# A first block's opening: modulation tiles used and turned as they land, the context loaded behind them and normed in the dense stage

## The diff under test

The context's transfer is moved behind the four modulation tiles and behind the `kv` tile, which is issued as soon as tile 1 has been used; the table of constants follows the context. TensorE multiplies each modulation tile and turns its result before it goes on to the next, with the sums and the spread of `x` in between. VectorE multiplies `x` by its row factor in the first stage, without gain or shift; in the dense stage it applies gain and shift in one instruction per chunk. The context's squares are taken on ScalarE at the start of the dense stage, and the rest of its norm is a lane that steps between the dense units from unit 1 on.

```diff
@@ -662,6 +662,54 @@
         self.pe, self.act, self.dve = norm.pe_sums, norm.act_sums, norm.dve_sums
+class Modulate(Side):
+    def __init__(self, norm, gain, shift):
+        self.norm, self.gain, self.shift = norm, gain, shift
+    def pe(self, pe):
+        yield
+    act = pe
+    def dve(self, dve):
+        norm = self.norm
+        for k in range(norm.kc):
+            at = norm.out[:, k, 0:norm.tokens]
+            norm.core.nc.vector.tensor_scalar(at, at, self.gain(k), self.shift(k), ALU.mult, ALU.add).then_inc(norm.s["shifted"].sem, norm.s["shifted"].add(1))
+        yield
+    def ready(self, pe, k):
+        pe.wait_ge(self.norm.s["shifted"].sem, self.norm.s["shifted"].at(k + 1))
+class SquaresLanded(Side):
+    def __init__(self, norm, landed, tables):
+        self.norm, self.landed, self.tables = norm, landed, tables
+    def pe(self, pe):
+        yield
+    def act(self, act):
+        norm = self.norm
+        self.landed(act)
+        for k in range(norm.kc):
+            norm.core.nc.scalar.activation(norm.squares[:, k, 0:norm.tokens], norm.x[:, k, 0:norm.tokens],
+                                           ACT.Square).then_inc(norm.s["squared"].sem, norm.s["squared"].add(1))
+        yield
+    def dve(self, dve):
+        self.landed(dve)
+        self.tables(dve)
+        yield
+    def ready(self, pe, k):
+        pass
 class NormRest(Side):
@@ -1435,14 +1483,15 @@
     silu_c = core.work[:, 1536:1792].rearrange("p (k m) -> p k m", k=KC)
     rows_a = flat[4][:, 0:4 * SLOT_COLS].rearrange("p (i c) -> p i c", i=4)
     rows_b = flat[3][:, 3072:4096].rearrange("p (i c) -> p i c", i=2)
-    norm_x = Norm(core, 0, x, KC, SEQ, S6[:, :, 0:SEQ], h, gain(0), D, shift=shift(0, 0), square="act")
-    norm_c = Norm(core, 1, ctx_x, KC, CTX, S5[:, :, 0:CTX], hc, gain(8), D, shift=shift(0, 1), square="act", banks=(0, 2, 7),
+    norm_x = Norm(core, 0, x, KC, SEQ, S6[:, :, 0:SEQ], h, None, D, square="act")
+    norm_c = Norm(core, 1, ctx_x, KC, CTX, S5[:, :, 0:CTX], hc, gain(8), D, shift=shift(0, 1), square="ahead", banks=(6, 7, 6),
                   keep=core.small[:, 0:0], root_at=37)
     norm_c.keep = core.work[:, 0:CTX]
-    pairs = [(core.common[:, :], dram["common"]), (p1, dram["p1"]), (x, dram["x"]), (ctx_x, dram["ctx"])]
+    pairs = [(core.common[:, :], dram["common"]), (p1, dram["p1"]), (x, dram["x"])]
     loaded = lambda engine, n: engine.wait_ge(core.loaded.sem, core.loaded.at(16 * n))
     norm_x.x_ready = lambda act, k: None
-    sums = [NormSums(norm_x), NormSums(norm_c)]
+    at_context, at_tables = core.side[5]["step"], core.tables
+    landed_at = {}
     core.weight_limit = core.expert_tile + SLOTS - 1
     with core.stage() as block:
         @block.sync
@@ -1450,60 +1499,79 @@
             for dst, src in pairs:
                 sp.dma_start(dst, src).then_inc(core.loaded.sem, core.loaded.add(16))
             core.issue_weights(sp, 0)
-            sp.dma_start(core.area[:, 0:width], dram["first"]).then_inc(core.tables.sem, core.tables.add(16))
+            core.issue_weights(sp, 2)
+            landed_at["context"] = at_context.at(at_context.add(16))
+            sp.dma_start(ctx_x, dram["ctx"]).then_inc(at_context.sem, 16)
+            landed_at["tables"] = at_tables.at(at_tables.add(16))
+            sp.dma_start(core.area[:, 0:width], dram["first"]).then_inc(at_tables.sem, 16)
             core.done = 4
             core.issue_weights(sp, 4)
-            sp.wait_ge(core.tables.sem, core.tables.at(16))
         @block.tensor
         def _(pe):
-            loaded(pe, 4)
-            for side in sums:
-                for _ in side.steps("pe", pe):
-                    pass
-            pe.wait_ge(core.ada["silu"].sem, core.ada["silu"].at(1))
-            for i in range(4):
+            def modulation(i):
                 core.weight_ready(pe, i)
                 w = core.ring_tile(i)
                 for k in range(KC):
                     j = 32 * (k % 4)
-                    mm = nc.tensor.matmul(core.bank[3 + i][j:j + 32, :], silu_c[:, k, :], w[:, k, :], start=k < 4, stop=k >= 4)
+                    mm = nc.tensor.matmul(core.bank[3 + i % 3][j:j + 32, :], silu_c[:, k, :], w[:, k, :], start=k < 4, stop=k >= 4)
                 mm.then_inc(core.weight_used.sem, 1)
-            for i in range(4):
+            def turn(i):
                 pe.wait_ge(core.ada["rows"].sem, core.ada["rows"].at(i + 1))
                 for c in range(4):
                     j = 4 * i + c
                     mm = nc.tensor.matmul(core.bank[1][:, 2 * j:2 * j + 2], rows_a[:, i, c * P:(c + 1) * P], core.c("common", "pick16")[:, 0:2],
                                           start=True, stop=True)
-            mm.then_inc(core.ada["turned"].sem, core.ada["turned"].add(1))
+                return mm
+            loaded(pe, 3)
+            of_x = norm_x.pe_sums(pe)
+            next(of_x)
+            pe.wait_ge(core.ada["silu"].sem, core.ada["silu"].at(1))
+            modulation(0)
+            next(of_x)
+            turn(0)
+            modulation(1)
+            next(norm_x.pe_spread(pe))
+            turn(1)
+            modulation(2)
+            turn(2)
+            modulation(3)
+            turn(3).then_inc(core.ada["turned"].sem, core.ada["turned"].add(1))
         @block.scalar
         def _(act):
-            loaded(act, 4)
+            def rows(i):
+                act.wait_ge(core.weight_used.sem, i + 1)
+                nc.scalar.copy(rows_a[:, i, :], core.bank[3 + i % 3][:, :]).then_inc(core.ada["rows"].sem, core.ada["rows"].add(1))
+            loaded(act, 3)
             act.wait_ge(core.ada["cleared"].sem, core.ada["cleared"].at(1))
             nc.scalar.activation(silu_c[:, :, 0:2], cols("cc", 0, 16).rearrange("p (k j) -> p k j", j=2),
                                  ACT.Silu).then_inc(core.ada["silu"].sem, core.ada["silu"].add(1))
-            for side in sums:
-                for _ in side.steps("act", act):
-                    pass
+            of_x = norm_x.act_sums(act)
+            next(of_x)
+            next(of_x)
             for i in range(4):
-                act.wait_ge(core.weight_used.sem, i + 1)
-                nc.scalar.copy(rows_a[:, i, :], core.bank[3 + i][:, :]).then_inc(core.ada["rows"].sem, core.ada["rows"].add(1))
+                rows(i)
         @block.vector
         def _(dve):
             for e, at in core.eps.items():
                 nc.vector.memset(at, e)
             nc.vector.memset(core.work[:, 1536:1792], 0.0).then_inc(core.ada["cleared"].sem, core.ada["cleared"].add(1))
-            loaded(dve, 4)
+            loaded(dve, 3)
             nc.vector.tensor_scalar(core.sinks, cols("sink", 0, 16), 8.0, None, ALU.mult)
-            for side in sums:
-                for _ in side.steps("dve", dve):
-                    pass
+            of_x = norm_x.dve_sums(dve)
+            next(of_x)
+            next(of_x)
+            dve.wait_ge(norm_x.s["spread"].sem, norm_x.s["spread"].at(1))
+            for k in range(KC):
+                nc.vector.tensor_tensor(h[:, k, :], x[:, k, :], norm_x.spread, ALU.mult)
             step = Chain(dve, core.dve_step)
             dve.wait_ge(core.ada["turned"].sem, core.ada["turned"].at(1))
@@ -1567,9 +1635,12 @@
     for i, tile in enumerate(tiles):
         jobs += [tile] + ([(f"ada{4 + i}", ada_groups(i))] if i < 8 else [])
     jobs.append(("gb", units_of(of_h, SEQ, gate_of(gb, 8, va_read))))
-    rest = [NormRest(norm_x), NormRest(norm_c)]
-    stage = DenseStage(core, jobs, banks=range(5), before=rest, loads=[(ws, dram["w_spatial"]), (bsB, dram["b_spatial"].partition_broadcast(P))])
-    stage.ready = {0: [rest[0].ready], 6: [rest[1].ready]}
+    until = lambda engine, count, name: engine.wait_ge(count.sem, landed_at[name])
+    modulate = Modulate(norm_x, gain(0), shift(0, 0))
+    squares_c = SquaresLanded(norm_c, lambda engine: until(engine, at_context, "context"), lambda engine: until(engine, at_tables, "tables"))
+    stage = DenseStage(core, jobs, banks=range(5), before=[modulate, squares_c], loads=[(ws, dram["w_spatial"]), (bsB, dram["b_spatial"].partition_broadcast(P))])
+    stage.ready = {0: [modulate.ready], 6: [norm_c.ready]}
+    stage.transfers = lambda sp: until(sp, at_tables, "tables")
     rot = core.c("common", "rot16")
     rope_k = Rope(core, 2, kT, 2, SEQ, rot, cos, sin, (6, 7), core.work[:, 0:512], first=lambda pe, c: stage.wait_evicted(pe, "kv", c))
     swap_k = Exchange(core, 4, kT, kS, 2, SEQ, (6, 7), lambda pe, c: pe.wait_ge(rope_k.s["step"].sem, rope_k.s["step"].at(2 * c + 2)))
@@ -1590,7 +1661,7 @@
                          lambda dve, g: stage.wait_evicted(dve, f"u{g // 4}", g % 4), lambda dve, t: stage.wait_evicted(dve, "va1", t))
     at = {stage.first[f"ada{4 + i}"] + 1: i for i in range(8)}
     ada = AdaTurn(core, lambda i: rows_b[:, i % 2, :], core.bank[5], at, lambda pe, i: stage.wait_evicted(pe, f"ada{4 + i}", 0), len(stage.units))
```

(2 more changed lines are left out.)

## The program it belongs to

```python
def first_block(...):                        # the parts that the change touches
    ada = silu(c) @ w_ada + b_ada            # w_ada is 1024 x 6144; likewise for c_ctx
    shift, scale = ada[0:1024], ada[1024:2048]
    h  = rmsnorm(x,   norm1_g) * (1 + scale)     + shift       # 512 x 1024
    hc = rmsnorm(ctx, norm1_g) * (1 + scale_ctx) + shift_ctx   # 256 x 1024
    k, v, q, ... = h @ w_in                  # k and v of the context come from hc
    ...
```

## Baseline

| | before |
|---|---|
| median of 3 runs | 3789.33 us (3788.1 to 3790.58) |
| the profiled execution's own time | 3793.01 us |
| its span in the profile | 3791.2 us |
| TensorE matmul busy in the span | 3515.1 us (93%) |
| VectorE, ScalarE busy | 1254.6 us (33%), 667.7 us (18%) |
| mean granted TensorE clock | 0.979 of full |

### Its profile

The page is one execution under the profiler, slowest core; times in us unless marked ns, Lnnn a source line. Parts: engine busy times, 40 slices in busy tenths (PEclk is TensorE's granted clock), DMA queues, the critical chain, the costliest instruction groups (busy, mean ns, idle before and its releaser), DMA issues. The chain is left out here.

```text
span 3791.2 us, 56148 instructions
## 1 busy us (share of the span) xinstructions
PE 3515.1 (93%) x24756; PEld 2331.1 (61%) x24756; DVE 1254.6 (33%) x2682; ACT 667.7 (18%) x1477; POOL 77.6 (2%) x128
## 2 busy tenths in 40 slices
PE   7999999898888889889888899999999999999997
PEld 5444678533323333247677787788888855887766
DVE  1211356310111101133666312325532623544344
ACT  2011550200000000013343114112100001101232
POOL 0000000000000000000222000000000000000000
PEclk8999999899999999999899999999999999999999
DMA  5333101799999999950000210222222111221110
GB/s 222 129 133 111 45 3 66 281 428 428 428 428 425 423 425 425 428 230 7 3 4 4 85 56 23 78 81 72 85 89 89 67 67 45 89 84 39 53 62 23
DMA packets 125843, 593.74 MB, mean 157 GB/s; under 512 B 7296, under 2 KB 37632, under 8 KB 99232
## 3 DMA queue, kind: packets, MB, share of 16 engines
q1 hardware_dynamic: 125600, 590.14, 39.0%
HBM read 588.02 MB, written 2.10 MB: 156 GB/s over the span
## 5 line engine op out<-in xcount | busy, mean ns | idle before, releaser
L393 PE MATMUL banks<-slabs,ring 128*128 128x264 f32 (+3 forms) x2504 | 743.3, 455 | 5.4 <-PEq L323 2.5
L2581 PE MATMUL banks<-slabs,ring 128*128 128x256 f32 (+1 forms) x3080 | 678.9, 381 | 0.0
L2581 PEld LDWEIGHTS banks<-slabs,ring 128*128 128x128 f32 x3080 | 583.7, 190 | 90.8 <-issue 7.0
L393 PEld LDWEIGHTS banks<-slabs,ring 128*128 128x128 f32 (+1 forms) x2504 | 471.2, 191 | 247.5 <-issue 185.5
L1920 PE MATMUL banks<-ring,slabs 128*64 128x512 f32 x2304 | 518.3, 598 | 83.3 <-DMA ring<-in_w_exp 71.5
L1920 PEld LDWEIGHTS banks<-ring,slabs 128*64 128x64 f32 x2304 | 163.2, 137 | 414.2 <-issue 318.8
L1920 PE MATMUL banks<-slabs 128*64 128x512 f32 x768 | 171.8, 596 | 21.3 <-DMA slabs<-in_w_exp 18.4
L2057 DVE TENSOR_TENSOR work<-work,banks 128x512 f32<-128x512 f32 x32 | 22.0, 688 | 486.3 <-PE banks L1920 486.3
L2786 PE MATMUL banks<-slabs,ring 128*128 128x264 f32 x768 | 172.4, 386 | 1.6 <-issue 1.6
L2786 PEld LDWEIGHTS banks<-slabs,ring 128*128 128x128 f32 x768 | 145.8, 190 | 26.8 <-issue 1.9
L393 PE MATMUL banks<-ring,slabs 128*128 128x512 f32 (+3 forms) x560 | 158.7, 439 | 0.8 <-PEq L323 0.8
(11 more groups left out here) (529 smaller groups left out, 3759.1 us busy)
## 6 DMA issues: line engine op xcount, KB each, us to landing
ring<-in_w_exp SPq DMA_DIRECT2D x144, 2048.0 KB, 15.8
slabs<-in_w_exp SPq DMA_DIRECT2D x48, 2048.0 KB, 32.2
ring<-in_w_in SPq DMA_DIRECT2D x19, 2048.0 KB, 11.1
ring<-in_w_ff SPq DMA_DIRECT2D x16, 2048.0 KB, 8.3
ring<-in_even_w_in SPq DMA_DIRECT2D x14, 2048.0 KB, 7.8
ring<-in_w_ada SPq DMA_DIRECT2D x12, 2048.0 KB, 8.5
ring<-in_w_out SPq DMA_DIRECT2D x4, 2048.0 KB, 7.6
ring<-in_even_w_out SPq DMA_DIRECT2D x4, 2048.0 KB, 7.8
```

The costliest lines, as they stand in the source:

```text
L393: mm = core.nc.tensor.matmul(to, lhsT, rhs, start=kk0 + k < g, stop=kk0 + k >= kcs - g)
L2581: last = mm(self.bank[p, which], a[:, k, :], b[:, k, :], start=k == 0, stop=k == h - 1)
```

## Timing with the edit

New time over old: 0.9984, so close to no change.

| | before | after |
|---|---|---|
| median of 16 runs each | 3789.23 us (3782.49 to 3796.45) | 3784.23 us (3779.61 to 3787.21) |
| ratio | | 0.9984 (95% interval 0.9978 to 0.9991) |
| the profiled execution's own span | 3791.2 us | 3780.9 us |
| mean granted TensorE clock | 0.979 | 0.984 |
| fourth modulation tile's product starts | 34.51 us | 32.05 us |

The medians are 5.0 us apart; the interval of the ratio is 3.4 to 8.3 us of 3789. The kernel is faster, by about 0.16%. The last row of the table is the mark used from here on: the unit on tile `ada4`, the first one behind all ten units of `kv`, from which on TensorE runs the same instructions in the same order in both kernels.

A forecast was written before the change was run, and what follows sets the result against it. The prediction took the modulation tiles' landing, then TensorE, to bound the opening. First dense matmul 9.7 us earlier, less 2.2 us for the context's norm, nets 7.5 us: 3781.8 us, taken as 3782.0 us, range 3779.0 to 3785.5.

The forecast's parts named there:

- The context out of the way brings the fourth tile 2.6 us sooner, and the landing bounds: Opening: without the context's 1024 KB ahead, the fourth modulation tile lands at about 31.9 us instead of 34.5 us.
- Behind the last tile remain its product, a copy and eight turning matmuls, and the turns end at 37.6 us: Opening: product 1.8 to 2.8 us, eight turning matmuls 1.75 us at half clock; turns end at 37.6 instead of 44.2 us.
- From the end of the turns to the first dense matmul 1.5 us instead of 4.5 us: Before the first dense matmul: spread (2.90 us) and two-engine scale-and-shift chain leave; 1.5 us expected instead of 4.5 us.
- The context's norm costs 2.2 us of TensorE between dense units, the other engines' shares nothing: Dense stage: 16 narrow matmuls about 0.9 us, sums and spread some 1.3 us; ScalarE's and VectorE's shares fit beneath six units.
- The rival, half clock for a further 12 us of dense work, and units waiting for the context: Dense stage: TensorE stays at half clock, units 6 on wait for the context; about 3791 us; chance of slower 0.04.
- Behind this stage the rest shifts whole, net 7.5 us, so 3781.8 us: After the opening: TensorE is busy throughout, so the net gain of 9.7 - 2.2 = 7.5 us reaches the total time.

## Review

### Why the prediction was right in its mechanism and 2 us off in its sum

The main cause of the gain is that less work stands between the landing of the last modulation tile and the first dense matmul, and that this tile lands sooner, as the context's 1024 KB no longer come ahead of it. In the traces the first dense matmul starts at 38.66 and 37.86 us (two executions) instead of 48.77 and 47.47 us, about 9.9 us earlier (forecast: 9.7 us); 2.0 us of that are given back by the context's norm between the dense units. What is left, some 8 us, shows at the mark, which is the first dense unit behind the tile `kv`; from it on TensorE does the same work in both kernels: 83.82 and 83.16 us instead of 92.14 and 91.43 us. The median of 16 runs fell by 5.0 us to 3784.23 us, and that of a second set by 6.5 us.

In the first pair of profiles the 10.1 us at the first dense matmul are 2.5 us of landing, 4.6 us from the last product's start to the end of the turns (2.1 us of it the order of the turns, the rest the clock, as the kernel before ran all its turns at half clock in that execution) and 3.0 us behind the turns. In the second pair 9.6 us are 4.4 us, 2.2 us and 3.0 us.

Point by point:

- *The context out of the way brings the fourth tile 2.6 us sooner, and the landing bounds.* Right. Its product starts 2.5 us earlier (34.51 to 32.05 us) in the first pair of profiles and 4.4 us (35.41 to 30.99 us) in the second. With the context alone issued ahead of the tiles again, the product started 2.34 us and the first dense matmul 2.64 us later than in the change.
- *Behind the last tile remain its product, a copy and eight turning matmuls, and the turns end at 37.6 us.* Right: 37.15 and 36.35 us. The 44.23 us of before had 32 turning matmuls at 1.2 GHz (6.99 us); a second execution of that kernel ran them at 2.4 GHz in 4.04 us and ended them at 42.92 us. So the saving was 7.1 us in one pair of profiles and 6.6 us in the other, but only some 2 us are due to the new order of the turns: with all four turns put back behind the fourth product, product to end of turns took 7.50 us against 5.36 us, with the slow clock on the product in both. The prediction had read the whole 6.99 us as a fixed cost of before, where 2.95 us of it was the clock of that execution. That the turns still ended near 37.6 us, and 6.6 us earlier than in the second profile of before, is partly luck: the fourth tile landed 4.4 us sooner in that pair, and not 2.6 us.
- *From the end of the turns to the first dense matmul 1.5 us instead of 4.5 us.* Right: 1.51 us in both profiles of the change; with the multiplication of `x` by its row factor alone back in the dense stage, 4.54 us. The `kv` tile, which could have bounded instead, landed at about 37.2 us, as forecast. Of the 3.03 us, 2.08 us is the spread on TensorE, at half clock, and 0.95 us the second engine on the way to the first chunk. A smaller part is that gain and shift are now one operation on operands in SBUF, the core's main on-chip memory: one instruction takes 540 ns, where scaling a chunk with the factors read from PSUM, the memory that TensorE writes to, takes 741 ns. The Trainium skill, page "VectorE: DVE Perf Modes", section "The perf-mode tier table (the rule you actually need)", has float32 `tensor_scalar` from SBUF at the 2x rate. Its section "Why PSUM operands drop a tier" says that any operand in PSUM caps a float32 operation at 1x. The two durations agree with both in direction, but as the two instructions differ in operation as well, they don't show which of the two it is.
- *The context's norm costs 2.2 us of TensorE between dense units, the other engines' shares nothing.* Right: from the end of the second dense unit to the mark it takes 29.72 us against 27.72 us for the same eight units, 2.00 us, in both profiles of the change, and no unit waited for the context.
- *The rival, half clock for a further 12 us of dense work, and units waiting for the context.* It did not come. The dense work of the change ran at half clock for some 3 us, TensorE was at 2.4 GHz from about 42 us, 10 us earlier than before, and no unit waited.
- *Behind this stage the rest shifts whole, net 7.5 us, so 3781.8 us.* The net at the end of the opening was 8.3 us in the two first profiles, and 7.6 to 9.0 us over all pairs of two profiles each. The two medians of 16 runs each show 5.0 us (3789.23 to 3784.23 us). This last step, from the opening to the median, is the one that missed, by 2.2 us against the forecast of 3782.0 us and inside its range, 3779.0 to 3785.5 us: it left out that the remaining 3.7 ms vary by more than what is sought. From the same mark to the end of the span, over the same 24445 matmuls of TensorE, it took 3699.1 and 3695.6 us in two executions of before, 3697.1 and 3698.9 us in two of the change, and 3690.4 to 3696.9 us in four executions in which only the opening was edited (span less the mark's start). The change does not lengthen that part, so far as eight executions show; they differ by 8.7 us among themselves, and by up to 6.6 us between two executions of one kernel. Nor do the intervals exclude 7.5 us: they are 3.4 to 8.3 us and 4.5 to 11.4 us.

What the variation is made of shows only loosely in the granted clock: of the 27 runs of before on one chip the slowest (3794.22 us) had a mean clock of 0.979 and the fastest (3780.38 us) 0.982, and of the 11 runs in the second set of the change the slowest (3786.39 us) 0.981 and the fastest (3775.52 us) 0.986. The profiled executions show short stretches at 1.2 GHz in other places each time, as in the opening, where the slow stretch fell on the third product twice, on the fourth at other times, and on the turns in the first profile of before and in part in others. The Trainium skill, page "TensorE: Matmul & The Clock Gate", section "What's actually happening", says of the number of slow matmuls at the start of a kernel that it is "run-variable". These traces show the same kind of variation 35 us behind the start, with 6.99 us and 4.04 us for the same 32 matmuls. That the clock makes all of the spread was not shown, and whether the true gain is 5 or 8 us stays open at this number of runs.

### What to carry to other kernels

Where an opening waits for its last load, list what stands behind that load on the chain to the first dense matmul, and move everything ahead of it that doesn't need it: here that was worth 2.5 us or more of landing, 2 us of small matmuls and 3 us of a chain over TensorE, VectorE and ScalarE, against 2 us of work put between dense units. The rest of the 9.6 to 10.1 us at the first dense matmul was landing and clock, which differ between executions. For a gain of 0.2% compare marks in two profiles of each kernel, up to the place from which the instruction streams are the same; one profile of each can be off by 3 us at a single step, and the two intervals of the gain were 5 and 7 us wide.

### What the runs showed of the hardware that was not expected

The granted clock moved a step of the chain by up to 3 us between executions of the same instructions: 32 turning matmuls in 6.99 us or 4.04 us, a modulation product in 1.92 us or up to 3.64 us. At the first dense matmul of before the effects partly cancelled (48.77 and 47.47 us): in the second execution the turns were 2.95 us shorter, but the product was 0.74 us longer and the tile 0.90 us later.

The landing of the fourth tile varied by 1.6 us among executions with the same bytes ahead of it (product start 30.45 to 32.05 us in five profiles whose context came behind the tiles). And the issue of one DMA on SyncE's queue, 0.4 to 0.9 us for most transfers, took 8.50 us for the table of constants at 25.31 us in the change, while the queue still held the last modulation tile, the `kv` tile and the context; it was 7.8 to 9.1 us in the five profiles with this order. No dense unit up to the mark waited for it.
